# Spreading eight conditioning dots over the gate steps of a two-block network

**Profiler page.** How to read it: one execution, slowest core, us unless ns; L and a number is a source line. 1 busy time by engine, 2 the same in 40 slices (tenths; PEclk the granted TensorE clock), 3 DMA queues, 4 the chain that set the end, 5 groups by cost and what they waited for, 6 DMA issues and landing times.

```text
span 2212.0 us, 33808 instructions
## 1 busy us (share of the span) xinstructions
PE 2159.3 (98%) x14082; PEld 1872.2 (85%) x14082; DVE 1674.6 (76%) x3056; ACT 979.6 (44%) x1574; POOL 109.6 (5%) x86
## 2 busy tenths in 40 slices
PE   5999999989999999999999999999999999999999
PEld 4988889978878877778888888867989889999999
DVE  5978889888668686547874899976368767677994
ACT  3448535684433354353222433321344446644552
POOL 0000000000000122210000000000000222100000
PEclk9999999999999999999999999999999999999999
DMA  9864378534331111125552355535542212664553
GB/s 343 276 222 152 115 252 257 163 131 158 92 96 58 58 58 39 39 73 185 180 191 96 124 197 196 197 118 186 162 116 77 77 58 77 181 217 155 191 181 124
DMA packets 280809, 324.53 MB, mean 147 GB/s; under 512 B 28496, under 2 KB 261456, under 8 KB 280528
## 3 DMA queue, kind: packets, MB, share of 16 engines
q1 hardware_dynamic: 280656, 322.36, 45.3%
HBM read 321.29 MB, written 1.05 MB: 146 GB/s over the span
## 4 chain that ended last, share of the span: by engine, by line
PE 87%; DVE 8%; ACT 3%; DMA 1%; issue 1%; POOL 0%; SPq 0%; ACTq 0%; DVEq 0%
PE ps L779 85%; DVE parts L2161 2%; DVE ring L2114 1%; DMA ring<-w_ada_t 1%; ACT w_high L1576 1%; PE ps L1305 1%; ACT hT L1761 0%; DVE arena L2297 0%; DMA c_rows<-c_row 0%; DVE arena L2303 0%; POOL parts L2060 0%; DVE parts L2568 0%; ACT arena L1686 0%; DVE arena L2600 0%; DVE arena L2298 0%
## 5 line engine op out<-in xcount | busy, mean ns | idle before, releaser
L779 PE MATMUL ps<-parts,w_high 128*128 128x256 f32 (+2 forms) x6632 | 1136.4, 321 | 9.6 <-ACT w_high L1576 6.5
L779 PEld LDWEIGHTS ps<-parts,w_high 128*128 128x128 f32 (+1 forms) x6632 | 967.0, 189 | 121.4 <-issue 20.5
L779 PE MATMUL ps<-parts,parts 128*128 128x256 f32 (+1 forms) x3508 | 609.5, 315 | 6.2 <-DVE parts L2386 2.4
L779 PEld LDWEIGHTS ps<-parts,parts 128*128 128x128 f32 x3508 | 509.7, 189 | 56.1 <-DVE parts L2386 3.3
L1576 ACT ACTIVATE w_high<-ring 128x1024 fp32r<-128x1024 f32 (+2 forms) x442 | 439.2, 1011 | 260.6 <-PE ps L779 145.4
L2568 DVE TENSOR_TENSOR parts<-ring,w_high 128x1024 fp32r<-128x1024 f32 (+2 forms) x282 | 323.7, 1154 | 118.1 <-ACT w_high L1576 117.8
L2114 DVE CUSTOM_DVE_ANT_0 ring<-ring,c_rows,cols 128x1024 f32<-128x1024 f32 x144 | 183.0, 1280 | 23.9 <-DMA ring<-ada_w_t 9.1
L2060 POOL TENSOR_TENSOR parts<-ring,w_high 128x512 fp32r<-128x512 f32 x80 | 109.2, 1391 | 1777.9 <-ACT w_high L1576 1777.9
L779 PE MATMUL ps<-arena 128*64 128x256 f32 (+7 forms) x928 | 180.5, 393 | 1.0 <-DVE arena L2765 0.5
L2600 DVE SCALAR_TENSOR_TENSOR arena<-arena,cols 128x512 f32<-128x512 f32 (+1 forms) x240 | 159.5, 664 | 6.2
L779 PEld LDWEIGHTS ps<-arena 128*128 128x128 f32 (+2 forms) x928 | 121.3, 169 | 46.2 <-issue 19.1
(11 more groups left out here) (272 smaller groups left out, 1796.1 us busy)
## 6 DMA issues: line engine op xcount, KB each, us to landing
ring<-w_in SPq DMA_DIRECT2D x118, 1024.0 KB, 5.4
ring<-ada_w_t SPq DMA_DIRECT2D x48, 1024.0 KB, 4.9
ring<-ffn_w_up SPq DMA_DIRECT2D x44, 1024.0 KB, 5.1
ring<-w_ada_t SPq DMA_DIRECT2D x24, 1024.0 KB, 7.7
ring<-w_out SPq DMA_DIRECT2D x16, 1024.0 KB, 5.0
ring<-ffn_w_down SPq DMA_DIRECT2D x16, 1024.0 KB, 5.1
ring<-w_out SPq DMA_DIRECT2D x16, 512.0 KB, 5.1
ring<-w_mlstm_out SPq DMA_DIRECT2D x8, 1024.0 KB, 5.0
```

What stands on the lines that cost most here:

```text
L779: return tensor.matmul(o, a, b, start=first, stop=last)
```

**Starting point.**

| what | value |
|---|---|
| time, median of 3 runs | 2216.54 us (2213.05 to 2217.16) |
| profiled execution | 2213.85 us, span 2212.0 us, granted clock 0.994 |
| TensorE busy (PE) | 2159.3 us, 98% of the span |
| VectorE busy (DVE) | 1674.6 us, 76% |
| ScalarE busy (ACT) | 979.6 us, 44% |
| TensorE busy, 420 to 480 us (gate steps, second layer) | 58.22 of 60 us |
| TensorE busy, 480 to 496 us (first output steps) | 11.29 of 16 us |
| TensorE busy, 496 to 570 us | 73.98 of 74 us |
| one conditioning dot (line 2114) | 1280 ns |

**Task.**

```python
mod = jax.nn.silu(c) @ w_ada + b_ada            # (1, 3*D) per layer of block 1; block 2: 6*D, two vectors
shift, scale, gate = jnp.split(mod, 3, axis=-1)
h = _rmsnorm(x, norm_g) * (1.0 + scale[:, None, :]) + shift[:, None, :]
proj = h @ w_in                                 # rq rk rv rg xbc dt z fq fk fv fg f
ssd = _rmsnorm(_ssd(xs, dt, A, Bm, Cm) * silu(z), ssd_norm_g)
log_f = jax.nn.log_sigmoid(f_raw + b_forget)
fox = _forgetting_attention(fq, fk, fv, log_f) * silu(fg)
out = jnp.concatenate([ret, ssd, fox], axis=-1) @ w_out
return x + gate[:, None, :] * out
```

**Modification.** Two tiles of the second block (four dots each) change host. They were reduced at the first two output slabs of the second layer, two dots ahead of each half. Now they are loaded ahead of the slabs rg0 and z2 of that layer, and the eight dots are made one by one, one in each gate step, ahead of that step's remainders; the last comes ahead of the first output slab's. The dots hosted by the second forgetting-value slab are made before the gate logarithms are waited for, in both layers. The two conditioning rows are loaded behind the first forgetting query slab of the first layer, in place of the first z slab. The value product of the last forgetting head goes between the products of that output step, in place of behind them.

```diff
+SPREAD_HOSTS = [("rg", 1, 0), ("z", 1, 2)]
...
-    host([..., ("fk", 1, 1), ("wo", 1, 1, 0, 0), ("wo", 1, 1, 1, 0), ("wo", 1, 1, 2, 1)], slots[2, 0][:8])
+    host([..., ("fk", 1, 1)] + SPREAD_HOSTS + [("wo", 1, 1, 2, 1)], slots[2, 0][:8])
...
-                if slots[n][0] == ("z", 0, 0):
+                if slots[n][0] == ("fq", 0, 0):
                     for vector in (1, 2):
                         load("c_rows", c_row[:, vector, :], ...)
...
-                    project_out(h // 2, 0, h % 2)
+                    project_out(h // 2, 0, h % 2, ahead_of_lows=(lambda: fox_values(FOX_HEADS - 1)) if h == FOX_HEADS - 1 else None)
...
-                fox_values(FOX_HEADS - 1)
...
+            def ada_dots(slot, j, streams):    # the body of ada_tile before, for the given vectors
...
+            def spread_dot(n):
+
+                slot, = ada_hosts[SPREAD_HOSTS[n // 4]]
+                ada_dots(slot, n % 4 // 2, conditioning_streams(slot)[n % 2:n % 2 + 1])
...
-                for host in (("rv", l, 0), ("rv", l, 1), ("fv", l, 0)):
+                for host in (("rv", l, 0), ("rv", l, 1), ("fv", l, 0), ("fv", l, 1)):
                     ada_tiles(host, 0)
                     ada_tiles(host, 1)
                 v.wait_ge(*when(("logs", l)))
...
-                ada_tiles(("fv", l, 1), 0)
-                ada_tiles(("fv", l, 1), 1)
                 weights_low("xbc", 0, (0,))
...
                     if t + 1 < KT:
+                        if l == DEPTH - 1:
+                            spread_dot(t)
                         weights_low(*SSD_GATES[t + 1])
...
                 ssd_out(7)
                 ssd_low(6)
+                if l == DEPTH - 1:
+                    spread_dot(KT - 1)
                 weights_low_out(0)
```

More of the change, by code:

```diff
@@ L208, in conditioning_slots @@
     host([("xbc", 1, 1), ("rk", 1, 0), ("rk", 1, 1)], l1[9:])
-    host([("rv", 1, 0), ("rv", 1, 1), ("fv", 1, 0), ("fv", 1, 1), ("fk", 1, 1), ("wo", 1, 1, 0, 0), ("wo", 1, 1, 1, 0), ("wo", 1, 1, 2, 1)], slots[2, 0][:8])
+    host([("rv", 1, 0), ("rv", 1, 1), ("fv", 1, 0), ("fv", 1, 1), ("fk", 1, 1)] + SPREAD_HOSTS + [("wo", 1, 1, 2, 1)], slots[2, 0][:8])
     gates = [("bg", 0, n // 4, n % 4) for n in range(GATES_WHOLE, 12)]
@@ L1058, in first_layer, with project_out @@
                     ssd_step(t)
-                def project_out(s, half, j):
+                def project_out(s, half, j, ahead_of_lows=None):
                     name = ("wo", 1, l, s, half)
@@ L1065, in project_out @@
                     u = ps[:, units[("wo1", l, s, half)], j * SEQ:(j + 1) * SEQ]
-                    i = split_strip(u, name, j, 0, mixed_low, half * KT, end=SEQ, high=[mixed_high(half * KT + k) for k in range(KT)])
+                    i = split_strip(u, name, j, 0, mixed_low, half * KT, end=SEQ, high=[mixed_high(half * KT + k) for k in range(KT)], ahead_of_lows=ahead_of_lows)
                     i.then_inc(*pe.step(("used_half", half_no[name, j]), *([("full", ("wo1", l, s, half)), ("used", name)] if j else [])))
@@ L2096, in _ @@
             dotted = []
-            def ada_tile(slot, j):
+            def ada_dots(slot, j, streams):
                 _, blk, l, s = slot
@@ L2104, in ada_tile @@
                 v.wait_ge(*when(("slot", slot)))
-                streams = conditioning_streams(slot)
                 for stream in streams:
                     v.wait_ge(*when(("silu", stream)))
-                    last = stream == streams[-1]
+                    last = stream == conditioning_streams(slot)[-1]
                     if not last and dotted:
@@ L2114, in ada_tile @@
                     vector.tensor_tensor_reduce(out=place if last else ada_dot[:, :], in0=place, in1=c_row[:, stream, :], scale=1.0, scalar=bias[:, t:t + 1], op0=ALU.mult, op1=ALU.add, accum_out=o).then_inc(*v.step(*([("mod", blk, l, t), ("used", slot)] if last else [dotted[-1]])))
+            def ada_tile(slot, j):
+                ada_dots(slot, j, conditioning_streams(slot))
             def ada_tiles(host, j):
-                for slot in ada_hosts.get(host, ()):
+                for slot in ada_hosts.get(host, ()) if host not in SPREAD_HOSTS else ():
                     ada_tile(slot, j)
+            def spread_dot(n):
+                slot, = ada_hosts[SPREAD_HOSTS[n // 4]]
+                ada_dots(slot, n % 4 // 2, conditioning_streams(slot)[n % 2:n % 2 + 1])
             def first_layer(l):
```

**Estimate beforehand.** TensorE was taken to bound the kernel, with little slack in the second layer's gate steps; two load stalls, early conditioning rows and small gains summed to 6.1 + 3.2 - 2.7 - 0.3 = +6.3 us, so 2222.8 us, range 2212 to 2228.

**After the run.** New time over old: 1.0028, so close to no change.

| | before | after |
|---|---|---|
| time, median of 5 runs | 2216.54 us (2213.05 to 2220.2) | 2224.89 us (2223.53 to 2225.24) |
| ratio to before | | 1.0028, 95% interval 1.0015 to 1.0040 |
| profiled execution | 2213.85 us, span 2212.0 us | 2224.41 us, span 2222.6 us |
| mean granted clock | 0.994 | 0.990 |

The account below looks back on a forecast made before the run.

Parts of the forecast that it names:

- The mechanism: Second layer's gate steps: late dots hold places in the five-place slab ring, delaying two loads by 6.1 and 3.2 us.
- the ring of weight slabs: Five places between ScalarE and VectorE, each refilled when its last reader is done; forecast to cost 6.1 and 3.2 us.
- The first stall: Gate steps: z slab 2's load waits for dot 3, takes 5.4 us to land, and rounding stalls 6.1 us.
- The second stall: First output slab's load waits for dot 7, near 484.1, lands near 489.1; second head's transposition comes 3.2 us later.
- The other side: Both slabs fetched in time, no stalls: TensorE's three waits go and the time is 2209 us; chance of faster 0.13.
- its sum of three waits: TensorE's waits of 2.74 us in the first layer and 2.43 and 2.28 us in the output steps all go.

**Why the prediction held, and where its terms were off.**

The forecast was 2222.8 us (2212 to 2228), slower; measured 2224.89 us, slower by 8.35 us where +6.3 was forecast. The mechanism was the forecast one; three terms of the sum were off, and that they met so nearly is in part luck.

**The main cause is the ring of weight slabs, not the dots.** Seven of the eight dots of 1.28 us fit into the holes of 1.54 us that VectorE had in each gate step, and the eighth stands ahead of the first output slab's remainder: with the same dots in the same steps and the two conditioning tiles loaded one slab later, the kernel took 2210.37 us, 14.5 us less than the changed kernel and 0.27% less than before, with gate steps as long as before. Only the eighth dot was seen by TensorE, in a wait of 1.23 us. In the changed kernel each tile is read in four steps and holds its place until the fourth dot. The fifth load behind it goes into that place and is wanted straight away. The load of slab z2 was issued 0.02 us after dot 3 and rounded 5.41 us later, with ScalarE idle for 6.08 us; the first output slab likewise behind dot 7, with 8.60 us. The Trainium skill, "DMA: Bandwidth & Descriptors", section "Rules for kernel authors", asks for a DMA to be issued early and its semaphore to be waited for late; by that rule the two loads had no time to hide in, and the trace agrees, with 5.41 us uncovered in both places.

**The first stall was sized right:** forecast 6.1 us, and the rounding of z2 moved by 6.18 us against that of the slab ahead of it. The matmuls behind it ran at the lower clock too (0.50 from 449 to 454 us), but the loss did not grow by that: the rounding of z2 was 2.56 us later than before, and that of fg1, three slabs on, 2.58 us. With the first tile alone loaded one slab later the wait was gone and the kernel took 2215.93 us.

**The second stall was sized too low:** the second head's transposition was forecast 3.2 us late and came 5.34 us late, of which 3.84 us were left on balance. The forecast let that transposition wait for the head's probabilities and took TensorE to come back at its full speed. The probabilities were ready at 498.49 us, but TensorE came to them 1.9 us later, without a wait in between. It had been idle for 7.62 us, and the granted clock was 0.50 (1.2 GHz) from 493 to 499 us: the three sets of eight matmuls of that half took 5.49 us from start to the next work (493.36 to 498.85), against 3.3 us of TensorE time for the same three sets with both tiles loaded one slab later (1.11 us for the first, and 483.08 + 1.09 - 482.02 = 2.15 us for the other two). By the next head's transposition 1.5 us came back, 1.3 us of it because the kernel before was slow there itself: behind its wait of 2.28 us two sets of eight matmuls took 3.34 us at a granted clock of 0.57, and 2.02 us in the changed kernel. The Trainium skill, "TensorE: Matmul & The Clock Gate", section "HAM oscillation — how this bites in real kernels", says that a wait for a load can drop the array to half its clock, so that the work behind the wait pays again; the trace agrees, 1.91 us against 1.07 us for eight matmuls.

**Loading the conditioning rows earlier in the first layer was sized low, for the same reason:** forecast 2.7 us, the wait that TensorE's row showed; the lead was still 3.6 us at the second layer's gate steps. In the kernel before, the matmuls behind that wait ran at a granted clock of 0.66 from 146 to 151 us, and the lead after it was 4.59 us. Some 1.1 us was lost again at the passage to the second layer, where the granted clock was 0.89 (286 to 317 us) against 0.94 (290 to 320 us); whether the clock is the cause was not tried. Loading the rows late again, with the rest of the change kept, cost 3.48 us.

**The dots ahead of the gate logarithms and the earlier last value product** were put at 0.3 us together. With the rows loaded late and these two kept, the second layer began 0.38 us later than before, not earlier: nothing that can be told.

**The sum.** In the profiled executions it came out as forecast up to the output steps, +6.42 us against +6.3, but by luck: the second stall, 0.6 us too low, and the gain of the early rows, 0.9 us too low, nearly cancelled with the 0.3 us of the two small terms. The rest was not forecast: 4.2 us in the two profiled executions, which arise in the second block, where the change does nothing, and some 2 us in the medians, whose place no trace shows.

**The other side**, 2209 us if the two slabs were fetched in time, is what loading both tiles one slab later came near: 2210.37 us. So the loss was the place of two loads in the queue. That its sum of three waits came so near is again partly luck. Of the waits in the output steps 1.23 us stayed, while the matmuls behind the waits that went also became faster, which the sum left out, so that this kernel led by 8.4 us after the first output steps. In its profiled execution 4.2 us of that were lost between 2030 and 2140 us, where the same matmuls took some 4% longer than before at a granted clock of 1.00 in both; the cause stays open.

**What to carry to other kernels.**

Before work on a buffer is spread over several steps, count which load takes the buffer's place next and when that load's data are wanted: here a dot that cost nothing where it stood held back a load of 5.4 us, and moving two loads by one slab turned 8.35 us of loss into 6.6 us of gain. Price a wait of TensorE with the matmuls behind it, not by its own length: compare the durations of the same matmuls right behind the wait and a little later.

**What the runs showed that was not expected.**

A wait of 2.74 us on TensorE was followed by a stretch of 5 us at a granted clock of 0.66, and waits of 5.85 and 7.62 us by 5 and 6 us at 0.50. The shorter waits were not alike: in the kernel before a wait of 2.43 us was followed by a granted clock of 1.00 (486 to 492 us), and the wait of 2.28 us behind it by 0.57 (495.5 to 499 us); with the dots back at the output slabs the first of the two, there 2.44 us, was followed by 0.62 (485.9 to 490 us).

Far from the change, the same matmuls took different times in the profiled executions. The forty matmuls of two columns in the second block, before, after, and with the dots back at the output slabs:

```profile
711.55 4.52 PE L779 MATMUL ps<-cst,arena 128*128 128x2 f32 x40
```

```profile
717.92 5.83 PE L780 MATMUL ps<-cst,arena 128*128 128x2 f32 x40
```

```profile
710.55 5.13 PE L780 MATMUL ps<-cst,arena 128*128 128x2 f32 x40
```

The granted clock over them was 1.00 before (711.5 to 716.1 us), 0.75 after (717.9 to 723.8 us) and 0.85 with the dots back (710.5 to 715.8 us). This group makes 1.5 us of the 4.2 us by which the changed kernel's profiled execution fell back in the second block. Another 1.6 us arise near 1660 us (granted clock 0.68 from 1660 to 1668 us, and 0.79 in the kernel before, 1652 to 1660 us) and 0.9 us near 1855 us, at a granted clock of 1.00. Stalls ahead are not needed for such a loss, as the kernel with the dots back has neither stall, and the one with only the first tile one slab later, which keeps the second stall, took 4.52 us for the group, as did the one with both tiles later. What sets the clock there stays open, and so does how much of the 2 us by which the two medians differ beyond the forecast comes from it.

The matmuls that the kernel with both tiles one slab later made more slowly, sixteen of them before and in that kernel:

```profile
2042.29 1.98 PE L779 MATMUL ps<-parts,w_high 128*128 128x256 f32 x16
```

```profile
2034.22 2.05 PE L780 MATMUL ps<-parts,w_high 128*128 128x256 f32 x16
```
